# Reading the page numbers of a quad ahead of its waits in a one-core decoder step

## The chip, the core and the metric

The kernel runs on one core of a Trainium2 chip, as one launch. The metric is the device time of that launch in microseconds (us). The core has a matrix engine (PE, whose weight loads are shown apart as PEld), a vector engine (DVE), a scalar engine (ACT), GpSimd (POOL) and SyncE (SP), which here only issues transfers. SP and POOL both issue the transfers that this change is about; 16 DMA engines carry them.

## The reference

One step of a one-layer decoder, for a prompt of 512 tokens (with 16 learned tokens ahead of it) and for 8 samples of 4 new tokens each, with 2048 past tokens in a paged cache. The layer is a half-step SwiGLU feed-forward, a mixer, and a second feed-forward, each followed by a LayerNorm. Only the mixer touches what is changed:

```python
def _sample_mixer(h, cache_k, cache_v, cache_idx_k, state_ret, page_table, layer, w_in, w_out):
    q, k, v, qi, ki, wi, rq, rk, rv, g = _project(h, w_in, pos)
    ki_past = cache_idx_k[layer, page_table].reshape(B, PAST_LEN, IDX_DIM).astype(ki.dtype)
    ...
    idx, valid = _indexer_topk(qi, wi, pos, ki_all, topk)       # 256 of 2052 keys
    phys = page_table[bidx, jnp.minimum(idx // PAGE_SIZE, n_pages - 1)]
    ...
    att = _sparse_attend(q, sel(cache_k, k), sel(cache_v, v), valid)
    ret, s_new = _retention_chunk(rq, rk, rv, state_ret[layer], _log_gamma())
    out = _mixer_out(att, ret, g, w_out)
```

`page_table` is 8 samples by 16 pages of int32. A page of keys or of values is 128 tokens by 512 numbers in fp32, 256 KB.

## The kernel before

The kernel computes the sparse attention of the samples densely: it reads every key page and every value page (128 of each), masks the logits that the indexer did not choose, and multiplies all value pages by the resulting probabilities. The samples stand in two groups `g` of four. A **quad** is one page number of the sequence for the four samples of a group, so four pages of 256 KB. There are 16 quads of keys and 16 of values in each group, 64 in all.

The buffer `kv` (in the tile `dring`) has eight slots of one page. Quads of even number use slots 0 to 3 and are loaded by SP; quads of odd number use slots 4 to 7 and are loaded by POOL. Each slot has two semaphores: `kv_free{s}`, which PE counts up when it has finished with the slot, and `kv_in{s}`, which the transfer counts up when it has landed. So the load of quad n+2 begins when PE gives back the slots of quad n.

The page number is only known at run time. It lies in `pt`, a small tile in SBUF, and `page_reg` (line 232) reads it into a register with `value_load`; the register then gives the address of the transfer. In the program a read is one TENSOR_LOAD and a few register instructions, and it runs on the sequencer of the engine that issues the transfer. `load_page` (line 235) does, for one page: wait for the slot, read the number, issue the transfer. Three helpers call it four times for a quad: `key_quads` (line 242), `value_quad` (line 247) and `value_quads` (line 252).

Every engine runs its own program in order. Around the changed code these orders matter:

- **Key stage.** PE (lines 525 to 547) alternates half a tile of the input projection (16 matmuls) with one key quad (32 small matmuls). It waits for all four slots before it starts a quad. SP issues one weight load and then one key quad (lines 311 to 315), POOL only key quads (lines 1488 to 1493).
- **Value stage.** PE takes the value quads one at a time between other work (`value_pages`, line 551), and waits for each slot just before its two matmuls. First come late tiles of the projection, then eight steps `u` of the rotary embedding (lines 653 to 661): two matmuls with `rot`, some transposes (`turned_values`), one quad. Then follows the retention. In what follows the value quads of the first group have the numbers 0 to 15, those of the second group 16 and up.
- In a rotary step DVE multiplies and adds (lines 1281 and 1284) and counts up `rope_done`. POOL makes the other product, `zc` (line 1506), which DVE needs for its sum. POOL's program has value quads 3, 5 and 7, then `zc` 2 and 3, quad 9, `zc` 4 and 5, quad 11, `zc` 6 and 7, quad 13, quad 15 (lines 1502 to 1509). A `zc` waits until DVE has finished the step two before it.

Of the kernel before, what the change touches and what calls it, by code (L numbers as in the profile page):

```python
# [25 lines left out]
NPAGE = PAST // PAGE  # L26
# [38 lines left out]
@contextmanager  # L65
def loop(eng, count, steps):

    start = [(t, t.n, k) for t, k in steps]
    with eng.Fori(0, count) as i:
        for t, n, k in start:  # L70
            t.n = i * k + n
        yield i
    for t, n, k in start:
        t.n = n + count * k
# [13 lines left out]
def build(nc, x_t, wg1, wu1, wd1, wg2, wu2, wd2, w_in, w_out, k_pool, v_pool, i_pool, state, pages,  # L88
          consts, rope_tab, ret_tab, acc_tab, y_o, k_o, v_o, i_o, rp_o, rs_o):
    wgs, wus, wds = [wg1, wg2], [wu1, wu2], [wd1, wd2]  # L90
    with ExitStack() as ctx:  # L91
# [5 lines left out]
        def sem(name):  # L97
            if name not in sems:
                sems[name] = ctx.enter_context(nc.semaphore(name))
            return sems[name]  # L100
# [64 lines left out]
        kv = dring[:, 0:4096].rearrange("p (s n) -> p s n", s=8)  # L165
# [66 lines left out]
        def page_reg(eng, at):  # L232
            return eng.value_load(pt[0:1, bass.ds(at, 1)], min_val=0, max_val=k_pool.shape[0] - 1)

        def load_page(eng, s, at, pool, free):

            if free is not None:
                eng.wait_ge(free.sem, free.up())
            pg = page_reg(eng, at)
            eng.dma_start(kv[:, s, :], pool[bass.ds(pg, 1)].rearrange("a p n -> (a p) n")).then_inc(sem(f"kv_in{s}"), 16)  # L240

        def key_quads(eng, g, c, quad, free):

            for b4 in range(4):
                load_page(eng, 4 * (quad % 2) + b4, c * 4 + (4 * g + b4) * NPAGE + quad, k_pool, free[b4])

        def value_quad(eng, g, pg, free):

            for b4 in range(4):
                load_page(eng, 4 * (pg % 2) + b4, pg + (4 * g + b4) * NPAGE, v_pool, free[b4])  # L250

        def value_quads(eng, g, par, free):

            with loop(eng, NPAGE // 2, [(f, 1) for f in free]) as c:
                for b4 in range(4):
                    load_page(eng, 4 * par + b4, c * 2 + (4 * g + b4) * NPAGE + par, v_pool, free[b4])

        def index_pages(eng, pr, parts=(0, 1)):

# [12 lines left out]
        def _(sp):  # L272
# [34 lines left out]
            for j in range(2):  # L307
                weight(j, w_in[FIRST + j])
                key_quads(sp, 0, 0, 2 * j, kvf if j else [None] * 4)
            for g in range(2):  # L310
                with loop(sp, 4 - (g == 0), [(f, 1) for f in free[:2]] + [(f, 2) for f in kvf]) as i:
                    c = i + (g == 0)
                    for j in range(2):
                        weight(j, w_in[bass.ds(c * 2 + FIRST + 8 * g + j, 1)].rearrange("a p n -> (a p) n"))
                        key_quads(sp, g, c, 2 * j, kvf)
# [4 lines left out]
            sp.dma_start(v_o, z[:, V:V + 4, :]).then_inc(sem("kvi_out"), 16)  # L320
            sp.dma_start(i_o, z[0:64, KW, :]).then_inc(sem("kvi_out"), 16)
            value_quads(sp, 0, 0, kvf)
            value_quad(sp, 1, 0, kvf)
            sp.wait_ge(sem("so_full"), 1)
            sp.wait_ge(sem("w_free3"), OUT_W[3])
            for b in range(3, NB):
                sp.dma_start(st_ap(b), state[b]).then_inc(sem(f"st_in{b}"), 16)
            for pg in range(2, NPAGE - HELD + 2, 2):
                value_quad(sp, 1, pg, kvf)
            sp.wait_ge(sem("dst_full"), NB)  # L330
            for s in range(3):
                weight(s, w_out[s])
            value_quad(sp, 1, 10, kvf)
            sp.wait_ge(sem("so_att"), 1)
            sp.wait_ge(sem("st_out"), 16 * NB)
# [1122 lines left out]
        def _(pool):  # L1458
# [26 lines left out]
            for b in range(3):  # L1485
                pool.dma_start(st[:, b, :], state[b]).then_inc(sem(f"st_in{b}"), 16)
            kvf = [Tally(sem(f"kv_free{4 + b4}")) for b4 in range(4)]
            key_quads(pool, 0, 0, 1, [None] * 4)
            key_quads(pool, 0, 0, 3, kvf)
            for g in range(2):  # L1490
# [165 lines left out]
```

## Time and profile before

| what | value |
|---|---|
| median of 3 runs | 1491.59 us (1490.43 to 1493.28) |
| profiled execution, its own time | 1494.77 us |
| span of the profile | 1492.0 us |
| PE busy | 1408.1 us, 94% of the span |
| DVE, ACT, POOL busy | 554.7, 417.3, 193.3 us |
| key stage (keys' first to last regular quad) | about 553 to 715 us |
| rotary steps and the first retention block | about 791 to 840 us |
| mean DMA rate | 118 GB/s over the span |

The profile is of one execution; the 2.8 us between its span and its own time lie around the program.
### The profile page before, as it was taken

What the parts mean: (1) busy time and instruction counts of PE and PEld (TensorE: products, weight loads), DVE (VectorE), ACT (ScalarE), POOL (GpSimd) and SP (SyncE); (2) the same over time, 40 slices, a digit from 0 to 9 for tenths busy, and PEclk for the clock granted to TensorE, in tenths of its full rate; (3) what the DMA queues carried; (4) which work ended last, traced back from release to release, by engine and by line L of the source; (5) the groups of instructions that cost most, each with busy time, mean ns of one, the idle gap of its engine ahead of it and who ended that gap; (6) DMA issues with size and microseconds to landing.
All of it is one profiled execution on the core that took longest, in us unless ns stands there. A gap on an engine that the chain in (4) does not pass through costs nothing. (4 is left out here: it accounts for less than half of the span.)

```text
span 1492.0 us, 27099 instructions
## 1 busy us (share of the span) xinstructions
PE 1408.1 (94%) x10150; PEld 1218.8 (82%) x10150; DVE 554.7 (37%) x1102; ACT 417.3 (28%) x622; POOL 193.3 (13%) x309
## 2 busy tenths in 40 slices
PE   6999999999999999999998868999899999999995
PEld 6999999999987647777774445567699999999994
DVE  3232323322250348992112356452533333322224
ACT  4333333212241230101141001340734343322223
POOL 0000000033213102122104211102500000000011
PEclk9999999999999989999999978999899999999998
DMA  5222222234312328878456754601022222223321
GB/s 190 86 87 83 88 86 87 66 108 115 87 63 77 100 78 254 258 246 257 164 176 228 227 168 150 209 10 57 24 91 84 84 84 87 95 69 85 89 83 60
DMA packets 65352, 176.76 MB, mean 118 GB/s; under 512 B 9681, under 2 KB 13778, under 8 KB 65042
## 3 DMA queue, kind: packets, MB, share of 16 engines
q1 hardware_dynamic: 49874, 131.30, 27.8%
q0 software_dynamic: 14560, 40.96, 8.9%
q10 hardware_dynamic: 864, 3.80, 0.7%
q8 instruction: 31, 0.51, 0.1%
q14 instruction: 23, 0.19, 0.0%
HBM read 169.00 MB, written 7.02 MB: 118 GB/s over the span
## 5 line engine op out<-in xcount | busy, mean ns | idle before, releaser
L366 PE MATMUL ps<-x_high,w_high 128*128 128x280 f32 (+1 forms) x1408 | 414.9, 295 | 16.6 <-DVE x_low L1079 10.8
L366 PE MATMUL ps<-x_high,w_low 128*128 128x280 f32 (+1 forms) x1408 | 412.2, 293 | 0.0
L366 PE MATMUL ps<-x_low,w_high 128*128 128x280 f32 (+1 forms) x1408 | 411.9, 293 | 0.0
L1073 DVE TENSOR_TENSOR w_low<-wring,w_high 128x1024 fp32r<-128x1024 f32 (+1 forms) x136 | 163.0, 1199 | 509.6 <-ACT w_high L840 509.5
L366 PEld LDWEIGHTS ps<-x_high,w_high 128*128 128x128 f32 x1408 | 269.0, 191 | 21.7 <-issue 12.6
L366 PEld LDWEIGHTS ps<-x_low,w_high 128*128 128x128 f32 x1408 | 269.0, 191 | 0.0
L366 PEld LDWEIGHTS ps<-x_high,w_low 128*128 128x128 f32 x1408 | 268.3, 191 | 0.0
L366 PE MATMUL ps<-xbuf,wring 128*128 128x280 f32 x1056 | 262.6, 405 | 1.2 <-ACT aux L840 0.9
L840 ACT ACTIVATE w_high<-wring 128x1024 fp32r<-128x1024 f32 (+1 forms) x136 | 140.7, 1035 | 424.3 <-PE ps L366 423.4
L366 PEld LDWEIGHTS ps<-xbuf,wring 128*128 128x128 f32 x1056 | 197.5, 191 | 58.2 <-issue 10.2
L366 PE MATMUL ps<-h_high,w_low 128*128 128x280 f32 (+1 forms) x704 | 203.8, 289 | 0.0
L366 PE MATMUL ps<-h_low,w_high 128*128 128x280 f32 (+1 forms) x704 | 203.6, 289 | 0.0
L366 PE MATMUL ps<-h_high,w_high 128*128 128x280 f32 (+1 forms) x704 | 203.6, 289 | 0.0
L366 PEld LDWEIGHTS ps<-h_low,w_high 128*128 128x128 f32 x704 | 132.3, 188 | 0.0
L366 PEld LDWEIGHTS ps<-h_high,w_low 128*128 128x128 f32 x704 | 132.3, 188 | 0.0
L366 PEld LDWEIGHTS ps<-h_high,w_high 128*128 128x128 f32 x704 | 132.3, 188 | 0.0
L840 ACT ACTIVATE big<-ps 128x560 f32<-128x560 f32 (+2 forms) x37 | 23.3, 633 | 259.9 <-PE ps L366 246.0
L840 ACT ACTIVATE scr<-ps 128x560 f32<-128x560 f32 (+9 forms) x130 | 66.5, 531 | 67.2 <-PE ps L366 42.8
L840 ACT ACT_TABLE_LOAD x50 | 64.2, 1283 | 58.8 <-PE ps L366 54.0
L266 POOL DMA_DIRECT2D lg<-in_i_pool x64 | 33.2, 519 | 346.4 <-issue 346.4
L240 POOL DMA_DIRECT2D dring<-in_k_pool x64 | 35.0, 547 | 182.7 <-issue 182.7
L240 POOL DMA_DIRECT2D dring<-in_v_pool x64 | 35.1, 549 | 165.7 <-issue 164.2
(190 smaller groups left out, 1195.7 us busy)
## 6 DMA issues: line engine op xcount, KB each, us to landing
wring<-in_wg SPq DMA_DIRECT2D x44, 512.0 KB, 3.5
wring<-in_wu SPq DMA_DIRECT2D x44, 512.0 KB, 3.5
wring<-in_w_in SPq DMA_DIRECT2D x33, 512.0 KB, 4.2
wring<-in_wd SPq DMA_DIRECT2D x32, 512.0 KB, 3.6
dring<-in_k_pool POOLq DMA_DIRECT2D x64, 256.0 KB, 3.6
dring<-in_k_pool SPq DMA_DIRECT2D x64, 256.0 KB, 3.3
dring<-in_v_pool POOLq DMA_DIRECT2D x64, 256.0 KB, 4.0
dring<-in_v_pool SPq DMA_DIRECT2D x64, 256.0 KB, 3.8
```

The lines of the kernel that those rows point to most:

```text
L240: eng.dma_start(kv[:, s, :], pool[bass.ds(pg, 1)].rearrange("a p n -> (a p) n")).then_inc(sem(f"kv_in{s}"), 16)
L266: eng.dma_start(kis[pr // 2][64 * b2:64 * b2 + 64, pr % 2, bass.ds(i * (4 * PAGE) + j * PAGE, PAGE)], i_pool[bass.ds(pg, 1)].rearrange("a ...
L366: return nc.tensor.matmul(out, lhs, rhs, start=start, stop=stop, **kw)
L840: return nc.scalar.activation(out, in_, func, **kw)
L1073: v.tensor_tensor(wl[:, to, 0:n], w4[:, s, 0:n], wh[:, to, 0:n].bitcast(F32), ALU.subtract) \
```

## The change

The four reads of a quad are put into one list ahead of the four waits; after them come, for each page, the wait for its slot and the transfer. The transfers, their order, their slots and their semaphores are the same. The three callers hand a list of four positions to one helper.

```diff
-        def load_page(eng, s, at, pool, free):
-
-            if free is not None:
-                eng.wait_ge(free.sem, free.up())
-            pg = page_reg(eng, at)
-            eng.dma_start(kv[:, s, :], pool[bass.ds(pg, 1)].rearrange("a p n -> (a p) n")).then_inc(sem(f"kv_in{s}"), 16)
+        def load_quad(eng, s0, ats, pool, free):
+
+            regs = [page_reg(eng, at) for at in ats]
+            for b4, pg in enumerate(regs):
+                if free[b4] is not None:
+                    eng.wait_ge(free[b4].sem, free[b4].up())
+                eng.dma_start(kv[:, s0 + b4, :], pool[bass.ds(pg, 1)].rearrange("a p n -> (a p) n")) \
+                    .then_inc(sem(f"kv_in{s0 + b4}"), 16)
 
         def key_quads(eng, g, c, quad, free):
 
-            for b4 in range(4):
-                load_page(eng, 4 * (quad % 2) + b4, c * 4 + (4 * g + b4) * NPAGE + quad, k_pool, free[b4])
+            load_quad(eng, 4 * (quad % 2), [c * 4 + (4 * g + b4) * NPAGE + quad for b4 in range(4)], k_pool, free)
 
         def value_quad(eng, g, pg, free):
 
-            for b4 in range(4):
-                load_page(eng, 4 * (pg % 2) + b4, pg + (4 * g + b4) * NPAGE, v_pool, free[b4])
+            load_quad(eng, 4 * (pg % 2), [pg + (4 * g + b4) * NPAGE for b4 in range(4)], v_pool, free)
 
         def value_quads(eng, g, par, free):
 
             with loop(eng, NPAGE // 2, [(f, 1) for f in free]) as c:
-                for b4 in range(4):
-                    load_page(eng, 4 * par + b4, c * 2 + (4 * g + b4) * NPAGE + par, v_pool, free[b4])
+                load_quad(eng, 4 * par, [c * 2 + (4 * g + b4) * NPAGE + par for b4 in range(4)], v_pool, free)
```

SP in the key loop, one quad, before (TENSOR_LOAD is the read, ISA are register instructions and the waits they carry):

```order
L233 ISA [waits kv_free0]
L233 TENSOR_LOAD pt
L233 ISA x2
L240 ISA
L240 DMA dring<-in_k_pool 128x512
L233 ISA [waits kv_free1]
L233 TENSOR_LOAD pt
L233 ISA x2
L240 ISA
L240 DMA dring<-in_k_pool 128x512
```

The same quad on SP after the change, up to its second transfer:

```order
L233 TENSOR_LOAD pt
L233 ISA x3
L233 TENSOR_LOAD pt
L233 ISA x3
L233 TENSOR_LOAD pt
L233 ISA x2
L240 REGISTER_ALU
L241 ISA [waits kv_free0]
L241 DMA dring<-in_k_pool 128x512
L241 ISA [waits kv_free1]
L241 DMA dring<-in_k_pool 128x512
```

Each read stood behind the wait for its own slot; now all of them stand ahead of the first wait, and between a slot's wait and its transfer no read is left.

POOL in the rotary steps, the products `zc` and the quad behind them, before:

```order
L1506 TENSOR_TENSOR scr<-big,scr 128x560 [waits rope_done] x2
L233 TENSOR_LOAD pt [waits kv_free4]
L233 ISA x2
L240 ISA
L240 DMA dring<-in_v_pool 128x512
L233 TENSOR_LOAD pt [waits kv_free5]
L233 ISA x2
L240 ISA
L240 DMA dring<-in_v_pool 128x512
```

And after the change:

```order
L1505 TENSOR_TENSOR scr<-big,scr 128x560 [waits rope_done] x2
L233 TENSOR_LOAD pt
L233 ISA x2
L233 TENSOR_LOAD pt
L233 ISA x2
L233 TENSOR_LOAD pt
L233 ISA x2
L233 TENSOR_LOAD pt
L233 ISA x2
L241 ISA [waits kv_free4]
L241 DMA dring<-in_v_pool 128x512
L241 ISA [waits kv_free5]
```

The reads are ahead of the slots' waits here too, but they still stand behind the two products and their wait for `rope_done`. On PE, DVE and ACT nothing is moved.

## Rows read from the trace of the kernel before

**Rows 1.** The page: the chain that ended last, shares of the span.

```profile
PE 28%; DVE 2%; ACT 2%; issue 0%; POOL 0%; ACTq 0%
```

**Rows 2.** Waits of PE: who it waited for, us in total, times, longest.

```profile
PE ps L366 <- DMA dring<-in_v_pool: 7.4, 11, 1.3
PE ps L366 <- DMA dring<-in_k_pool: 4.9, 6, 1.6
```

**Rows 3.** PE in time, key stage: start, us, operation, [idle before <-releaser].

```profile
578.85 1.08 PE L366 MATMUL ps<-dring,big 128*32 128x128 f32 x32 [0.44 <-DMA dring<-in_k_pool]
...
583.83 1.08 PE L366 MATMUL ps<-dring,big 128*32 128x128 f32 x32
```

**Rows 4.** PE in time, value stage, 792 to 840 us.

```profile
792.20 0.60 PE L369 MATMUL ps<-cst,big 128*128 128x128 f32 x4
...
800.54 1.21 PE L366 MATMUL ps<-big,cst 128*128 128x280 f32 x4
...
802.55 1.06 PE L366 MATMUL ps<-dring,lg 128*32 128x512 f32 x8
...
807.17 0.60 PE L369 MATMUL ps<-cst,big 128*16 128x128 f32 x4
...
813.58 1.21 PE L366 MATMUL ps<-big,cst 128*128 128x280 f32 x4
...
820.21 0.60 PE L369 MATMUL ps<-cst,big 128*128 128x128 f32 x4
...
825.93 1.21 PE L366 MATMUL ps<-big,cst 128*128 128x280 f32 x4
...
827.95 2.83 PE L366 MATMUL ps<-dring,lg 128*32 128x512 f32 x8
...
834.32 0.60 PE L369 MATMUL ps<-cst,big 128*128 128x128 f32 x4
...
839.12 1.06 PE L366 MATMUL ps<-aux,spare 32*32 32x512 f32 x8
```

**Rows 5.** Line 233, the read: count, duration in ns min/median/max.

```profile
L233 SPq TENSOR_LOAD <-pt x160: 262/272/1681, 464.1 to 952.2; - x160
```

**Rows 6.** SP in time: a key quad; a weight load; state loads, which need no read.

```profile
565.29 3.87 SPq L240 DMA_DIRECT2D dring<-in_k_pool  x4
569.43 0.33 SPq L279 DMA_DIRECT2D wring<-in_w_in  x1
...
840.24 1.79 SPq L327 DMA_DIRECT2D lg<-in_state  x4
```

**Rows 7.** POOL in time: state loads without a read; a key quad's first and last transfer.

```profile
490.71 1.65 POOL L1486 DMA_DIRECT2D dring<-in_state  x3
...
570.74 0.55 POOL L240 DMA_DIRECT2D dring<-in_k_pool  x1 [6.05 <-issue]
...
574.47 0.55 POOL L240 DMA_DIRECT2D dring<-in_k_pool  x1 [0.69 <-issue]
```

**Rows 8.** Page, transfers: KB each, median us from issue to landing.

```profile
dring<-in_v_pool POOLq DMA_DIRECT2D x64, 256.0 KB, 4.0
```

**Rows 9.** Stretches: us; busy by engine; PEclk, DMA share, GB/s.

```profile
553.00:715.00 162.00, 156.87 (x1524) 118.31 (x1523) 116.62 (x326) 14.39 (x23) 33.88 (x62) 1.00 0.80 250
791.10:839.20 48.10, 40.67 (x188) 16.50 (x188) 15.21 (x22) 7.50 (x12) 20.23 (x28) 1.00 0.76 239
...
795.00:800.00 5.00, 2.58 (x6) 0.41 (x6) 0.00 (x0) 0.00 (x0) 2.19 (x3) 1.00 1.00 362
```

**Rows 10.** SP in time, value stage: quad 6.

```profile
791.19 4.00 SPq L240 DMA_DIRECT2D dring<-in_v_pool  x4
```

**Rows 11.** POOL in time, value stage: `zc` 3 and the last transfer of quad 9; quad 15.

```profile
803.39 1.36 POOL L1506 TENSOR_TENSOR scr<-big,scr 128x560 f32<-128x560 f32 x1 [5.57 <-DVE big L1284]
...
808.27 0.55 POOL L240 DMA_DIRECT2D dring<-in_v_pool  x1 [0.61 <-issue]
...
830.51 0.55 POOL L240 DMA_DIRECT2D dring<-in_v_pool  x1 [5.21 <-issue]
```

## The prediction, made before the changed kernel ran

> **What bounds the kernel now.** I read the page first. PE is busy for 1408.1 of 1492.0 us, and the chain that ended last is PE's where it names an engine at length [rows 1]; it starts only after the mixer, so for the mixer I read PE's waits instead. Two of them name the pages: 7.4 us in 11 waits for value pages and 4.9 us in 6 waits for key pages [rows 2]. These are the only places where an earlier page can help. Then I read PE in order of time, because a wait is only idle time beyond the modelled end of a matmul.
>
> In the key stage a quad starts 4.98 us after the one before when nothing is late (578.85 to 583.83), and the late one shows 0.44 us of idle time [rows 3]. Idle time and lateness agree there, since PE waits once for four slots. In the value stage they do not. A quad whose pages are there takes 1.0 us (1.06 in the row, 0.06 of it overlap with the next) [rows 4]. The distances between its neighbours say what each late quad really cost:
>
> - quad 6: other work ends at 792.80, the next step starts at 800.54: 7.7 us less 1.0 is 6.7 late;
> - quad 9: 807.77 to 813.58: 5.8 less 1.0, 4.8 late;
> - quad 12: 820.81 to 825.93: 5.1 less 1.0, 4.1 late;
> - quad 13: one row of 2.83: 1.8 late;
> - quad 15: 834.92 to 839.12: 4.2 less 1.0, 3.2 late [rows 4].
>
> Together 20.6 us, nearly three times what the waits name. With the 4.9 us of the key stage, 25.5 us is all that the pages cost PE.
>
> **What a read costs and where it stands.** The read itself is 272 ns [rows 5], but its register instructions count too. One issue lasts SP 0.33 us, and four key pages take it 3.87: (3.87 - 0.33) / 3 = 1.18 us from page to page. Four state loads, which read nothing, take 1.79: (1.79 - 0.33) / 3 = 0.49 us apart [rows 6]. So a read costs SP 0.69 us. POOL's key pages are (574.47 - 570.74) / 3 = 1.24 us apart and its state loads 1.65 / 3 = 0.55 [rows 7]; with some 0.05 for the wait I take 0.60 as the new distance, and 0.6 us for a read. The Trainium skill (DMA: Bandwidth & Descriptors, "Latency and other measured facts") puts the floor of a tensor_load at about 600 ns; the trace has 272 for the instruction and about 600 only with all that belongs to the read, so the measurement is used. By the page's figure, as an estimate, with the other 0.4 us on top, a quad would gain 4.0 us on SP instead of 2.8.
>
> No instruction goes and none is added of weight: 256 reads and 256 page loads stay. What changes is where the reads lie. If the queue reaches the quad before the slots are free, all four reads lie in its wait, and the last transfer of a quad starts 4 x 0.69 = 2.8 us sooner on SP and 4 x 0.6 = 2.4 us sooner on POOL. If it arrives late, the sum of reads and issues is the same: the last transfer starts when it did and the first three reads later than before, 1.8 us on POOL and 2.1 on SP.
>
> **Key stage.** SP's work per two quads is four reads (2.8), four issues (2.0) and a weight load (about 0.6), 5.4 us of a period of 9.96; POOL's is 4.8. Both wait for the slots, so all reads are hidden, and the slack of 2.4 us and more is above the longest wait, 1.6 [rows 2]. DMA stands at 0.80 of its time here [rows 9]; 162 us less 5 asks for 0.83. All six waits go: 4.9 us, and with the rounding of the neighbours 5.0. Moving a quad's transfers up also brings SP's weight loads forward, which hides nothing and costs nothing, since PE names no wait for them. Bounds: 3 (if crowding keeps the two smallest waits and half of another) and 5.5.
>
> **Value stage, quad by quad.** SP's quad 6 is issued as soon as PE gives back the slots, 4 transfers in 4.00 us [rows 10], and SP has nothing else to do before it; quad 12 likewise. Their reads get hidden. POOL's quads 9 and 13 are another matter. The product `zc` 3 starts at 803.39, when DVE has released it, and the last transfer of quad 9 starts at 808.27 [rows 11]. The slots were free by 803.6, with the end of the quad of 802.55 [rows 4]. POOL's sequencer can't pass the product's wait, so the four reads are behind it before and after: 4 x 0.55 + 4 x 0.6 = 4.6 us either way. The gain there is nil. Quad 13 stands behind `zc` 7 in the same way. Quad 15 has no product ahead of it: POOL idles 5.21 us before it [rows 11], so its reads are hidden.
>
> How much of 2.8 or 2.4 us reaches PE is set by the transfers. A page lands 4.0 us after its issue on POOL at the median [rows 8], and in the stretch from 795 to 800, with quads 6 and 7 on the way, the DMA engines were at 1.00 of their time and 362 GB/s [rows 9]. That is 262144 / 362000 = 0.72 us per page, 5.8 us for two quads.
>
> - Quad 6: SP's transfers would start at 791.19 - 0.69 = 790.5, the last at 792.0, before POOL's. Its last page had started at 791.19 + 4.00 - 0.33 = 794.9 [rows 10] and landed about 1 us before 800.54. At 0.72 us per page, with some of POOL's between, it now lands near 795.9: 4.0 us saved of 6.7 (bounds 2.8 and 6.7).
> - Quad 9: 0 of 4.8. PE's step and DVE's release of `zc` 3 move up together with quad 6, so nothing is lost of the 4.0.
> - Quads 12 and 13 together: quad 12 could be 2.8 to 4.1 sooner, but quad 13 then becomes the late one. It hangs on `zc` 7, not on quad 12, and only its landing is less crowded. I take 2.0 of the two quads' 5.9 (bounds 0 and 4.1).
> - Quad 15: 2.4 us sooner by its issue, of 3.2 late, but two quads then land together. I take 1.5 (bounds 0 and 2.4).
>
> Sum 7.5. A check: the engines were at 0.76 over 48.1 us [rows 9], which is 36.6 us of full work, so the stretch can't shrink by more than 11.5 us at this efficiency. 7.5 asks for a share of 0.90.
>
> After 840 us PE waits for the retention's vector work, which no page holds up, and in the attention and feed-forward behind it no wait names a page at length; what PE gains by then stays gained, as each later load waits for PE and moves with it.
>
> **The sum.** 5.0 + 7.5 = 12.5 us. The profiled execution took 1494.77 us (span 1492.0), so it would take 1482.3. It stands 3.2 above the median of the runs; 1491.59 - 12.5 = 1479.1, and I predict 1479.
>
> **The rivals.**
>
> 1. *The value stage gives nothing.* The two queues share the 16 engines, and these are full at just the late places (362 GB/s at 1.00). Earlier issue then only makes a longer line, and with POOL's products ahead of quads 9 and 13 the stage ends when it did. For it: the full stretch. Against it: the mean share of 0.76, and the 4 us over which SP's four transfers of quad 6 are spread. Time: 1491.6 - 5.0 = 1486.6. The Trainium skill (Trainium Kernel Development and Optimization, "Key Constraints") says that transfers from SP, ACT and POOL run on the same 16 engines and interleave, and that issuing from several engines saves issue time alone; the rows show that issue time is what is late in part of the quads.
> 2. *All that the transfers allow.* PE's stalls in the value stage shrink until the engines are full: 11.5 us, with 5.0 from the keys. Time 1475.1. For it: less crowding for POOL's late quads, once SP's pages are out of the way. Against it: the products ahead of two quads.
> 3. *No effect.* The waits are kept up by landing time (4.0 us of about 8.5 from slot to landing), and what is saved in issue is given back in crowding, in both stages. Time 1491. Against it: in the key stage the share is 0.80 and a page's landing is no longer than in the value stage.
> 4. *Slower: the first page is held back by reads that nothing hides.* Place: the late quads of the value stage, where PE takes slot after slot, and POOL arrives behind its products. There three more reads stand ahead of the first transfer, 3 x 0.55 = 1.65 us, and the four transfers then come in a burst. If each of the five late quads lands 1.65 us later, and the key stage still gains 5.0, the sum is 8.2 - 5.0 = 3.2 slower, 1494.8. It decides from the point at which more than three quads are so exposed and the last page, not only the first, lands later. Against it: only quads 9 and 13 arrive late, and their last transfer is issued at the same time as before.
> 5. *The change doesn't do what it says*, because a read is put back behind a wait when the program is built. The order of the instructions shows all four ahead of the first wait; I give this nothing of its own.
>
> **How the numbers follow.** Forecast 0.55, rival 1 0.20, rival 2 0.13, rival 3 0.07, rival 4 0.05. About 0.2%, 3 us, is what a measurement of this kernel can tell from no change. The forecast and rivals 1 and 2 are faster by more: 0.88. No effect 0.07, slower 0.05. The bounds of the terms give gains from 3 + 2.8 = 5.8 to 5.5 + 11.5 = 17; with rival 1 inside and some room for transfers that run better than 362 GB/s, the range is 1472 to 1487.
>
> **What would show it.** After the change: no wait of PE of more than 0.3 us for key pages, and key quads 4.98 us apart throughout; SP's four transfers of a quad in about 1.8 us (3 x 0.49 + 0.33) and POOL's 0.55 to 0.65 apart; quad 9's last transfer still about 4.9 us after the start of `zc` 3; quads 9 and 13 still late, quad 6 late by under 3 us; a DMA share near 0.9 between the first rotary step and quad 15. The prediction is wrong if the waits for key pages remain, if quad 9 stops being late, or if the stretch of 48.1 us does not shrink by 4 to 11 us.

## The result: about 6 us faster, half of what was forecast

| what | before | after |
|---|---|---|
| median of 16 runs each, side by side | 1493.6 us (1490.43 to 1497.8) | 1487.82 us (1483.94 to 1491.0) |
| ratio of the times | | 0.996, 95% interval 0.9952 to 0.9968 |
| profiled execution, its own time | 1494.77 us | 1489.0 us |
| span of that profile | 1492.0 us | 1487.3 us |

The change gains 5.8 us; a later comparison gave 7.6. The forecast was 12.5 us and its range ended at 1487, just short of the time measured. The number nearest to it is that of the first rival, 1486.6.

Both profiles divide the program at the same places: up to the first key quad (553.4 and 553.5 us), from there to the last (160.30 us before, 154.43 after), the last key quad to the first rotary matmul (77.4 and 76.9), from there to the end of quad 15 (47.96 and 49.65), and the rest (652.9 and 652.8). So the whole gain shown lies in the key stage, and **the value stage, which was to give 7.5 us, gave nothing in this pair of profiles**.

The waits of PE after the change, in us in total, times, longest:

```profile
PE ps L365 <- DMA dring<-in_v_pool: 9.5, 7, 2.4
```

No wait for `in_k_pool` is left, where [rows 2] had 4.9 us in 6. The wait for value pages has grown from 7.4 to 9.5 and its longest from 1.3 to 2.4. PE in time, in the key stage (start, us, operation), answers [rows 3]:

```profile
578.45 1.08 PE L365 MATMUL ps<-dring,big 128*32 128x128 f32 x32
583.43 1.08 PE L365 MATMUL ps<-dring,big 128*32 128x128 f32 x32
```

The distance is 4.98 us, and it is so from quad to quad: 154.43 us from the first of the 32 to the last.

The value stage, PE in time, answers [rows 4]. A quad is eight matmuls of `dring,lg`; `big,cst` is the `rot` step that follows it.

```profile
784.87 1.21 PE L365 MATMUL ps<-big,cst 128*128 128x280 f32 x4
785.92 0.60 PE L368 MATMUL ps<-cst,big 128*128 128x128 f32 x4
786.97 1.58 PE L365 MATMUL ps<-dring,lg 128*32 128x512 f32 x4 [0.44 <-DMA dring<-in_v_pool]
790.72 1.04 PE L365 MATMUL ps<-dring,lg 128*32 128x512 f32 x2 [2.18 <-DMA dring<-in_v_pool]
792.01 1.92 PE L365 MATMUL ps<-dring,lg 128*32 128x512 f32 x2 [0.25 <-DMA dring<-in_v_pool]
793.86 1.98 PE L365 MATMUL ps<-big,cst 128*128 128x280 f32 x4
...
801.26 0.60 PE L368 MATMUL ps<-cst,big 128*16 128x128 f32 x4
804.16 1.02 PE L365 MATMUL ps<-dring,lg 128*32 128x512 f32 x2 [2.30 <-DMA dring<-in_v_pool]
807.62 3.97 PE L365 MATMUL ps<-dring,lg 128*32 128x512 f32 x6 [2.44 <-DMA dring<-in_v_pool]
811.52 1.69 PE L365 MATMUL ps<-big,cst 128*128 128x280 f32 x4
...
824.01 1.98 PE L365 MATMUL ps<-dring,lg 128*32 128x512 f32 x4 [0.50 <-DMA dring<-in_v_pool]
827.41 2.05 PE L365 MATMUL ps<-dring,lg 128*32 128x512 f32 x4 [1.42 <-DMA dring<-in_v_pool]
829.39 0.61 PE L368 MATMUL ps<-cst,big 128*16 128x128 f32 x4
```

By the reckoning of the prediction, quad 6 is 793.86 - 786.52 - 1.0 = 6.3 us late (6.7 before), and quad 9 is 811.52 - 801.86 - 1.0 = 8.7 late (4.8 before). In quad 6 the third slot, not the first, is what PE waits for. Were the transfers issued as forecast? SP's quad 6 and POOL's `zc` 3 with quad 9, in time:

```profile
784.26 1.99 SPq L241 DMA_DIRECT2D dring<-in_v_pool  x4
```

```profile
797.48 1.36 POOL L1505 TENSOR_TENSOR scr<-big,scr 128x560 f32<-128x560 f32 x1 [8.19 <-DVE big L1283]
800.25 2.33 POOL L241 DMA_DIRECT2D dring<-in_v_pool  x4 [1.41 <-issue]
```

They were. SP's four take 1.99 us where they took 4.00 [rows 10], 0.55 us apart. POOL's are 0.59 apart, and the last one starts 4.55 us after `zc` 3, 4.88 before [rows 11]. What changed is how long they take to land. Transfers of before and of after, for quads 6 and 7 and then for quads 9 and 10 (KB each, median us from issue to landing):

```profile
dring<-in_v_pool SPq DMA_DIRECT2D x4, 256.0 KB, 3.9
dring<-in_v_pool POOLq DMA_DIRECT2D x4, 256.0 KB, 4.5
...
dring<-in_v_pool POOLq DMA_DIRECT2D x4, 256.0 KB, 3.4
dring<-in_v_pool SPq DMA_DIRECT2D x4, 256.0 KB, 3.7
```

```profile
dring<-in_v_pool SPq DMA_DIRECT2D x4, 256.0 KB, 3.9
dring<-in_v_pool POOLq DMA_DIRECT2D x4, 256.0 KB, 5.7
...
dring<-in_v_pool POOLq DMA_DIRECT2D x4, 256.0 KB, 7.0
dring<-in_v_pool SPq DMA_DIRECT2D x4, 256.0 KB, 7.9
```

The landings of the single pages say it more sharply. In quad 6, SP's pages land 2.6, 2.6, 5.3 and 6.1 us after their issue, since POOL's four pages of quad 7 are issued between 785.57 and 787.36, right behind SP's third (785.40). Before, they took 2.7, 3.9, 4.0 and 4.7. What each queue moved from 788 to 792 us, while SP's last two pages of quad 6 and POOL's four of quad 7 were on their way (packets, MB, share of the engines):

```profile
q0 software_dynamic: 295, 0.98, 64.7%
q1 hardware_dynamic: 280, 0.51, 34.5%
```

In quads 9 and 10 eight pages are issued within 1.9 us (800.25 to 802.11), and the last lands 8.4 us later, at 810.54; in the two other profiles it takes 7.1 and 6.4 us. Eight pages at the 0.72 us of the prediction are 5.8 us of this.

Stretches after (us; busy by engine, PEclk, DMA share, GB/s):

```profile
553.00:715.00 162.00, 162.00 (x1549) 122.72 (x1548) 116.58 (x326) 14.97 (x24) 38.97 (x68) 1.00 0.82 262
784.87:834.53 49.66, 40.13 (x185) 17.07 (x181) 16.24 (x22) 7.49 (x12) 19.25 (x26) 0.90 0.67 224
...
806.00:807.00 1.00, 0.00 (x0) 0.00 (x0) 0.00 (x0) 0.00 (x0) 0.02 (x1) 0.50 1.00 395
807.00:808.00 1.00, 0.38 (x1) 0.18 (x2) 0.00 (x0) 0.00 (x0) 0.55 (x1) 0.50 0.40 154
808.00:809.00 1.00, 1.00 (x3) 0.18 (x2) 0.00 (x0) 0.00 (x0) 0.04 (x1) 0.50 0.28 92
```

The share of the DMA engines fell from 0.76 [rows 9] to 0.67, where 0.90 was forecast. The rows of single microseconds show the engines full while PE stands idle, and then at 0.40 and 0.28. All slots were filled at once and come free at once, so little new is on its way by then. But five of the eight pages land only between 808.55 and 810.54, so their last pieces do not come at the full rate of the engines either: the trace has only two DMA packets under way at a time from 807.9 to 808.4. Why is not shown.

The rows also show a granted clock of half speed, 1.2 GHz. It lasts from 805.7 to 812.5, after PE's wait, and there is another such stretch from 792.0 to 795.5. In the profile of before that the prediction used, the same steps were at full clock; two later profiles of before have half speed for 3.4 us each in them (from 795.0 and from 794.8).

### The profile page after: what moved, and what is told of

It reads as the page before. It is cut to its first block and busy times, and to the rows that moved or that the text cites. A ratio compares the mean times of both kernels' runs of the same rounds, so it can differ in the third digit from the quotient of the medians.

```text
span 1487.3 us, 27099 instructions
## 1 busy us (share of the span) xinstructions
PE 1405.3 (94%) x10150; PEld 1216.6 (82%) x10150; DVE 556.1 (37%) x1102; ACT 417.2 (28%) x622; POOL 193.6 (13%) x309
## 5 line engine op out<-in xcount | busy, mean ns | idle before, releaser
L365 PE MATMUL ps<-dring,lg 128*32 128x512 f32 x256 | 47.9, 664 | 9.5 <-DMA dring<-in_v_pool 9.5
```

The source lines that it names most:

```text
L365: return nc.tensor.matmul(out, lhs, rhs, start=start, stop=stop, **kw)
```

## The experiments

**Lateness** below is the prediction's measure, the distance between a quad's neighbours less what a punctual quad takes; its values and the prediction's agree within 0.3 us. **Stretch** is the time from the first rotary matmul to the end of quad 15. Both come from one profile each, the ratio from timed runs beside the kernel before, on the same chip.

| kernel | ratio (95% interval) | stretch | late: quads 6, 9, 12, 13, 15 |
|---|---|---|---|
| before, mean of 3 profiles | 1 | 49.4 | 7.3, 5.2, 4.5, 1.3, 4.5 |
| after, mean of 3 profiles | 0.996; 0.9947 (0.9932 to 0.9962) | 48.4 | 6.7, 7.6, 1.5, 5.0, 0 |
| keys only, two runs | 0.9983; 0.9974 | 49.6; 51.3 | 6.8, 5.1, 4.0, 1.7, 5.2; 8.0, 5.1, 4.9, 1.0, 5.2 |
| values only | 0.9985 | 47.7 | 7.0, 5.1, 1.7, 5.2, 0 |
| keys and SP's values | 0.994 (0.9924 to 0.9956) | 45.7 | 5.0, 6.3, 1.7, 5.2, 0 |
| keys and POOL's values | 0.9967 (0.9954 to 0.9981) | 48.4 | 8.1, 5.0, 2.2, 3.8, 0.6 |
| half pages, after; before | one run each | 38.6; 41.8 | 3.3, 4.0, 0, 3.8, 0; 5.3, 3.4, 2.7, 1.5, 2.3 |
| POOL's reads ahead of the products | 0.9919 (0.9904 to 0.9934) | 44.9 | 6.6, 5.1, 1.4, 3.4, 1.2 |
| filler matmuls | 0.9961 (0.9946 to 0.9977) | 49.2 | not comparable |
| slots split 3 to 1 | 0.9894 (0.9879 to 0.9909) | 40.7 | 3.1, 1.2, 1.5, 0.8, 0 |
| all numbers ahead | 0.991 (0.9895 to 0.9925) | 37.2 | 0.8, 3.3, 1.7, 3.6, 0, and quad 4: 3.3 |
| the same, read earlier | 0.9931 (0.9915 to 0.9947) | 41.3 | 5.1, 4.3, 1.5, 3.7, 0 |
| split, numbers ahead in SP | 0.9935 (0.9921 to 0.9949) | 34.2 | 0.9, 1.8, 0.8, 0.6, 0, and quad 4: 11.2 |
| split, SP's numbers between weights | 0.988 (0.9864 to 0.9895) | 37.4 | 4.1, 1.5, 0.9, 0.6, 0 |

**Each half of the change alone.** The helper that waits, reads and issues page by page is kept for one kind of page. Keys only, against the kernel before (the cuts that follow are against the changed kernel):

```diff
         def key_quads(eng, g, c, quad, free):
-            for b4 in range(4):
-                load_page(eng, 4 * (quad % 2) + b4, c * 4 + (4 * g + b4) * NPAGE + quad, k_pool, free[b4])
+            load_quad(eng, 4 * (quad % 2), [c * 4 + (4 * g + b4) * NPAGE + quad for b4 in range(4)], k_pool, free)
```

> Only the key quads read their four numbers ahead; value quads are as before. Theory A (the key stage gives all, the value stage gives a little back): about 5.5 to 6 us faster than before, thus 1 to 2 us faster than the full change; key quads 4.98 us apart, and from the first rotary matmul to the end of value quad 15 about 48 us, as before. Rival (the value stage gives its share too): only 4 to 5 us faster than before and slower than the full change.

> Only the value quads read their four numbers ahead; key quads are as before. Theory A: the waits for key pages stay at about 5 us, the stretch from the first rotary matmul to the end of value quad 15 is 49 to 50 us against 48.0, and the whole is within 2 us of before, or slower. Rival: 1 to 3 us faster than before.

Keys only took 1490.72 us beside 1494.15, and 1490.72 beside 1494.6 when it was run again:

> Key quads alone read ahead, beside the full change on the same chip. If the value stage gives nothing (or takes a little), this is within 1.5 us of the full change and some 5 us faster than before. If the value quads give their share, it is 2.5 us or more slower than the full change, as the two separate runs so far suggest.

Beside that second run the whole change took 1487.01 us. So the key part gives 3.4 to 3.9 us by the medians (2.5 to 3.9 by the ratios) and the value part 3.3 by itself (1490.84 beside 1494.15; 2.2 by the ratio, 0.9973 to 0.9998) and 3.7 on top of the keys. Together they are what the whole gives, within the intervals. Theory A of the two expectations, under which the keys alone would be faster than the whole, is refuted. The profile of values only shows where its part lies: quads 12, 13 and 15 are 6.9 us late instead of 10.4, quads 6 and 9 as late as ever (7.0 and 5.1; quad 9 is taken up again below); its key stage, in which nothing was changed, took 158.48 us, within what before shows.

**How far one profile can be trusted.** To size the value stage the two kernels were profiled again.

> The full change once more, for its profile: how much of quad 9's 8.8 us of lateness is of one execution. If reading ahead causes it, it is again above 7 us; if it is chance, it is about 5 us, as in the kernel with value quads alone.

> The full change, timed beside the run with the keys alone: 5 to 6 us faster than before. Its profile, the third: quad 9 late by 7 us or more again, quad 15 not late, the stretch from the first rotary matmul to the end of quad 15 between 47 and 50 us.

> The kernel before once more, for its profile: key quads' first to last 159 to 161 us, the stretch from the first rotary matmul to the end of quad 15. If it is about 48, reading ahead in the value stage gave nothing; if it is 50 or more, as in the two runs with the keys alone (49.6 and 51.3), the first profile was a lucky one and the value stage gave 2 to 3 us.

> As the run ahead of it, a third profile of the kernel before: the same two readings of 48 against 50 us or more.

Before's three key stages took 160.30, 159.34 and 157.50 us, and its stretches 47.96, 48.96 and 51.38. After's took 154.43 each time, and 49.65, 47.60 and 47.95. The profile on which the prediction rests had the longest key stage and the shortest stretch of the three. By the means the key stage gains 4.6 us and the stretch 1.0. The stretch gains 1.6 if the two profiles with the keys alone (49.6, 51.3) are counted with before's and the one with the values alone (47.7) with after's. The timed runs above give the value quads 2.2 to 3.7 us. That the value stage gave nothing is thus true of the first pair only; it gave between 1 and 4 us, and not 7.5.

**Is it the transfers?** Value pages are loaded with only 256 of their 512 columns; the rest of each slot keeps old contents.

```diff
...
+                n = 256 if pool is v_pool else 512
-                eng.dma_start(kv[:, s0 + b4, :], pool[bass.ds(pg, 1)].rearrange("a p n -> (a p) n")) \
+                eng.dma_start(kv[:, s0 + b4, 0:n], pool[bass.ds(pg, 1)].rearrange("a p n -> (a p) n")[:, 0:n]) \
```

> The full change, and of each value page only the first 256 of 512 columns are loaded (the other half of the values is left out). If the shared transfers are what holds the value stage (crowding), the stretch from the first rotary matmul to the end of quad 15 falls from 49.7 us to 36 or less, and quad 6 is hardly late; if POOL's place behind its products holds it, quads 9 and 13 stay late by 3 us or more and the stretch stays above 38 us.

> Key quads read ahead, value quads as before, and of each value page only the first 256 of 512 columns are loaded (the other half of the values is left out). With the transfers halved only issue is left as the limit. Crowding theory: here reading ahead would have paid, so this stretch is 5 us or more longer than that of the same kernel with value quads read ahead. If both stretches are within 1 us, the place of the reads is of no account even without crowding.

The second has the keys' reads ahead and the values' reads as before. The times were 1477.83 and 1480.24 us, beside 1494.15. The two stretches:

```profile
784.00:823.00 39.00, 34.86 (x185) 15.78 (x186) 14.92 (x19) 8.00 (x14) 19.27 (x26) 1.00 0.46 139
```

```profile
785.00:826.80 41.80, 38.02 (x191) 16.27 (x184) 15.20 (x22) 7.50 (x12) 19.18 (x27) 1.00 0.46 136
```

Half the bytes shorten the stretch of after by 9.8 us, from 48.4: the transfers are what holds most of it. With the DMA engines at 0.46, the reads ahead are worth 3.2 us of the stretch, and quad 6 gives 2.0 of them; at full size it is 1.0 to 1.6, and quad 6 gives 0.6 by the means of before and after. That points to crowding as what takes away the gain, but it is one profile each, the second expectation asked for 5 us or more, and the three stretches of before alone differ by 3.4. And crowding isn't all: even with half pages quad 6 is 3.3 late, and quads 9 and 13 are 4.0 and 3.8, and these two are behind POOL's products.

**Which queue crowds which.** Only SP's value quads, or only POOL's, are read ahead; the other queue stays paced by its reads.

```diff
-            load_quad(eng, 4 * (pg % 2), [pg + (4 * g + b4) * NPAGE for b4 in range(4)], v_pool, free)
+            (paced_quad if pg % 2 else load_quad)(eng, 4 * (pg % 2), [pg + (4 * g + b4) * NPAGE for b4 in range(4)], v_pool, free)
```

> Key quads read ahead; of the value quads only SP's (even) read ahead, POOL's are as before. If SP's quads crowd POOL's late ones, quad 12 is under 2 us late, but quad 9 is above 6 and quad 13 above 4, and quad 15 stays late by 3 us: the stretch is 49 us or more, the slowest of the variants. If there is no crowding, quads 9 and 13 are late as before (5 and 2 us) and the stretch is under 46 us.

> Key quads read ahead; of the value quads only POOL's (odd) read ahead, SP's are as before. Crowding theory: quad 9 is back at 5 us and quad 13 at 2, quad 12 stays at 4, quad 15 is not late: the stretch is 45 to 46.5 us, and the kernel 1.5 to 3 us faster than the full change. If POOL's own reads before the first transfer make quads 9 and 13 late, they stay at 7 and 5.

The expectation for the first failed: it was to be slower than the whole change and took 1485.82 us, beside 1494.6. Transfers of quads 9 and 10 in it:

```profile
dring<-in_v_pool POOLq DMA_DIRECT2D x4, 256.0 KB, 4.6
dring<-in_v_pool SPq DMA_DIRECT2D x4, 256.0 KB, 4.7
```

With POOL's pages 1.14 us apart, a page takes 4.6 or 4.7 us at the median instead of 7.0 and 7.9, and quad 9 is 6.3 late instead of 7.6 in the mean. Quad 6 is 5.0 late instead of 6.7, by far the least of the full-size kernels with even and odd quads on different queues and no more than a quad's numbers ahead. With POOL ahead and SP paced it is 8.1, no more than in one profile of before.

The expectation for the second failed too. It was to be 1.5 to 3 us faster than the whole change, with a stretch of 45 to 46.5 us; it took 1489.22 us, beside 1494.6 and the whole change's 1487.01, with a stretch of 48.4. Quad 9 was back at 5.0, as expected, but quad 13 stayed at 3.8 where 2 was expected.

Read together: POOL's quad 7, when it comes in a burst, costs quad 6 some 2 us, for PE needs quad 7 only after quad 6 and a `rot` step, yet its pages get the larger share of the engines; and SP's quad 10, issued with it, costs quad 9 in a like way.

The lateness of quad 9 goes with its head start, from POOL's first transfer to SP's first of quad 10. It is 0.2 us in all three profiles of after (quad 9 late by 8.8, 7.1 and 6.9), 2.2 before (5.0), 1.2 with SP paced (5.0) and 1.6 with POOL paced (6.3; its last page is issued 1.1 us later for the pacing). With values only it is 1.3, and quad 9 is 5.1 late: there `zc` 3 happened to start 1.2 us ahead of PE's next `rot` instead of 0.2, because PE's steps just before it ran at half clock (`rot` 2.24 us instead of 1.21).

The Trainium skill (DMA: Bandwidth & Descriptors, "Issuing engines are not separate DMA queues") says that transfers begun by SP, ACT and GpSimd interleave on the same 16 engines and that using several only saves the issuing sequencer's time. The landings agree, and add what it means here: SP's last page of quad 10 lands at 810.54 and POOL's last of quad 9 at 809.63, although the latter was needed a whole step sooner.

**POOL's reads ahead of its products.** What the prediction had named as the reason for quad 9: a product's wait can't be passed.

```diff
...
             for u in range(2, 8):
+                if u % 2 == 0:
+                    regs = [page_reg(pool, 7 + u + b4 * NPAGE) for b4 in range(4)]
                 pool.wait_ge(sem("rope_done"), u - 1)
                 ...
                 if u % 2:
-                    value_quad(pool, 0, 6 + u, kvf)
+                    load_quad(pool, 4, None, v_pool, kvf, regs)
```

> The full change, and POOL reads the numbers of value quads 9, 11 and 13 also ahead of the products zc and their wait. If POOL's place behind the products is what keeps quads 9 and 13 late, their last transfer starts 2.2 us sooner after the product (about 2.6 us after the start of zc 3 instead of 4.6) and each is about 2 us less late: 3 to 4 us faster than the full change. If shared transfers alone keep them late, the lateness moves to the next quads and the time stays within 1 us of the full change.

1482.92 us beside 1495.5. POOL in time:

```profile
797.59 1.36 POOL L1507 TENSOR_TENSOR scr<-big,scr 128x560 f32<-128x560 f32 x1 [6.55 <-DVE big L1283]
798.90 2.20 POOL L241 DMA_DIRECT2D dring<-in_v_pool  x4
```

The first transfer starts 1.31 us after `zc` 3 instead of 2.77, the head start over quad 10 is 1.7 us, quad 9 is 5.1 late instead of 7.6, and the stretch is 3.5 us shorter than after's mean. So the three more reads ahead of the first transfer do harm, and mostly by eating up the head start: with values only the first transfer came as late after the product as in after (2.77), but 1.3 us ahead of SP's, and quad 9 was 5.1 late as well.

**Is it the clock?** Unused matmuls fill PE's waits: ten before the third slot of quad 6, eight before each of the first two of quad 9. The added wait ahead of quad 9 keeps them from writing where results are still being copied out.

```diff
+                    if n == 9:
+                        pe.wait_ge(sem("tr_done"), 3)
                     for b4 in range(4):
+                        for _ in range({(6, 2): 10, (9, 0): 8, (9, 1): 8}.get((n, b4), 0)):
+                            mm(ps[:, 3 if n == 6 else 2, 0:HALF], c("rot"), z[:, V, 0:HALF])
```

> The full change, with matmuls added that nothing uses: 10 ahead of the third slot of value quad 6 and 8 ahead of each of the first two slots of quad 9, about 2 us each, so that PE is not idle in one piece there. If the low clock in the stretch costs time, the clock stays at full speed there and the stretch is 1 to 3 us shorter although PE does more; if it costs nothing, the time stays or rises by up to 2 us.

1489.43 us beside 1495.5. The stretch, at full clock throughout, is no shorter:

```profile
784.90:834.10 49.20, 47.07 (x236) 25.39 (x232) 16.12 (x21) 7.49 (x12) 19.26 (x26) 1.00 0.65 225
```

In the first profile of after the half clock did cost: the `rot` matmuls at 793.86 took 1.98 us instead of 1.21 and those at 811.52 took 1.69, and the pair of page matmuls ahead of each took about 1.9 (792.01) instead of 1.0 (804.16). Together that is some 3 us, an estimate from these rows. But the filler can't tell what full clock is worth, for it was longer than the waits. Its ten matmuls in quad 6 took 4.98 us where some 2 were expected, and PE came to the third slot at 794.34, when the last page of the quad had been in for 1.6 us (792.69). In quad 9 PE took the last three slots from 811.21, 2.0 us after the last page (809.22). So the share of the clock stays open.

**Give each quad's pages both queues.** SP loads three slots and POOL one of every value quad of the first group, in PE's order.

```diff
...
-            value_quads(sp, 0, 0, kvf)
...
+            with loop(sp, NPAGE // 2, [(t, 1) for t in slot.values()]) as c:
+                for par in range(2):
+                    load_part(sp, c, par, (0, 1, 2), slot)
...
-                if u % 2:
-                    value_quad(pool, 0, 6 + u, kvf)
+                load_part(pool, (6 + u) // 2, u % 2, (3,), slot)
...
```

> The full change, but in the first group of values SP loads three slots of every quad and POOL one, so both queues work on the quad that is needed next and POOL reads one number where it read four. If crowding by the quad after the next is a cause, quad 6 is 2 us or more less late, and the stretch to the end of quad 15 falls from 49.7 to 44 us or less (8 steps at about 3.6 us and the rest): 5 us faster than the full change or more. If the plain rate of the engines is the limit, quad 6 stays 6 us late and the gain is under 2 us.

1478.64 us beside 1495.5, the time forecast for the change itself. The transfers of the stretch's start (quad 6, and POOL's page of quad 7) and the stretch:

```profile
dring<-in_v_pool SPq DMA_DIRECT2D x3, 256.0 KB, 2.7
dring<-in_v_pool POOLq DMA_DIRECT2D x2, 256.0 KB, 3.6
...
785.03:825.70 40.67, 36.87 (x185) 16.72 (x181) 14.63 (x22) 7.49 (x12) 13.79 (x16) 1.00 0.85 269
```

A page lands sooner, the share rises to 0.85, and quads 6, 9, 12, 13 and 15 are 6.6 us late in all instead of 20.8 in after's mean. New small delays appear at quads 8, 10, 11 and 14 (2.0, 1.5, 1.1 and 2.8), so 14.0 of the 20.8 us are left. The bytes and the DMA engines are the same as after's. What differs is that the queues hardly work on two quads at once, that POOL has one read between products instead of four, and that POOL's queue, with its larger packets, carries one page in four instead of one in two. This run doesn't separate the three.

**Reads further ahead.** The numbers of the later value quads are read at one place, behind the issue of quads 2 and 3: with the split by SP alone, for quads 4 to 15; with even and odd quads by both SP and POOL, each for its own.

> The 3:1 split of the value quads over SP and POOL, and SP reads all numbers of quads 4 to 15 of the first group before the wait ahead of quad 4, so that it only waits and issues in the rotary steps. If SP's reads (3 x 0.69 of about 3.5 us per quad) still limit the split kernel, quads 8 to 14 are less than 1 us late each and the stretch falls from 40.7 to 36 us or less: 3 to 5 us faster than the split alone. If the transfers limit it (0.84 of their time), the gain is under 2 us.

> Even quads on SP and odd on POOL as in the full change, but the numbers of all value quads from 4 and 5 to 15 are read before the stage, by both. If place of the reads is what is left, it beats the kernel with POOL's reads ahead of the products (stretch 44.9 us) by 2 us or more. If crowding between the even and the odd quad is what is left, quad 6 stays above 6 us late, quad 9 at 5, and the stretch is 43 to 46 us.

The second, on SP:

```diff
-            value_quads(sp, 0, 0, kvf)
+            value_quad(sp, 0, 0, kvf)
+            value_quad(sp, 0, 2, kvf)
+            ahead = {pg: quad_regs(sp, pg) for pg in range(4, NPAGE, 2)}
+            for pg in ahead:
+                load_quad(sp, 0, None, v_pool, kvf, ahead[pg])
```

With the split, SP's 36 reads at once held quad 4 back (1484.01 us, beside 1493.87); its waits, where quad 4's is the longest:

```profile
PE ps L390 <- DMA dring<-in_v_pool: 8.8, 3, 7.6
```

With even and odd quads it was 1480.21, and quad 4 was 3.3 late. The last two move the reads to where SP waits for room for its last weights. Without the split POOL's go to its wait ahead of quad 3; with it POOL reads as in the plain split, and SP reads the numbers of quads 13 to 15 behind quad 3. SP's part with the split:

```diff
+            ahead = {}
             for j in range(8):
                 weight(j % 4, w_in[RV + j])
+                for pg in {4: (4, 5, 6), 5: (7, 8, 9), 6: (10, 11, 12)}.get(j, ()):
+                    ahead[pg] = part_regs(sp, pg // 2, pg % 2, (0, 1, 2))
```

> As the kernel with all value numbers of quads 4 to 15 read ahead, but read where the queues idle long before: SP between its last weight loads (8 reads, 5.5 us, in each of three gaps of 7.5 us and more), POOL in its long wait ahead of quad 3. The quad 4 that was 3.3 us late is no longer late, the rotary stretch stays near 37 us: 3 us faster than that kernel, near 1477. If the stretch goes back to 44 us or more, its 37.2 came from the delay of quad 4, which let the pages of quads 6 and 7 come early.

> The 3:1 split with SP's numbers read between its last weight loads (9 reads in each gap). If the 34.2 us of the rotary stretch was bought with quad 4's 11.2 us of lateness, the stretch goes back to 38 to 41 us and the time is about 1476 to 1478.6, little better than the plain split. If the early numbers alone made it, it stays at 34 to 36 us and the time falls to about 1473.

Without the split that took 1482.87 us, no better than 1480.21, the intervals overlapping: quad 4 is punctual, and quad 6 is 5.1 late instead of 0.8. That fits the second half of its expectation: the wait at quad 4 had given the later quads time, and without it the crowding comes back at quad 6. With the split it took 1475.99 us beside 1493.24, the best of the study:

```profile
PE ps L392 <- DMA dring<-in_v_pool: 3.3, 4, 1.8
...
784.91:822.35 37.44, 34.16 (x184) 16.21 (x180) 14.83 (x22) 7.50 (x12) 13.73 (x16) 1.00 0.90 298
```

The share is 0.90, which the prediction had asked of the change, at a stretch of 37.44 us. Its interval (0.9864 to 0.9895) overlaps that of the plain split, so a gain of the early reads over the split alone is likely but not shown.

## Why the prediction was wrong, step by step

- **Cost and place of a read**: right. SP's transfers are 0.55 us apart (0.49 forecast) and POOL's 0.59 (0.60), and no read is left between them.
- **Key stage, 5.0 us**: right. Every wait went and the quads are 4.98 us apart. It is 5.9 us against the profile of before that was used, 4.6 against the mean of three, and 3.4 and 3.9 in the timed runs with the keys alone.
- **Quad 6, 4.0 us of 6.7: the step that failed.** It gave 0.4 in the profiled pair and 0.6 in the means. The working let SP's pages land at 0.72 us each "with some of POOL's between". But POOL's four pages of quad 7 are bunched as well, and POOL's queue moved 0.98 MB to SP's 0.51 while both had pages on the way, so SP's third and fourth pages took 5.3 and 6.1 us. With half pages quad 6 gains 2.0 us, and with POOL paced 2.3 (7.3 less 5.0).
- **Quad 9, 0 us: failed in the other direction.** "The gain there is nil", said the working, as the last transfer starts at the same time after the product; that is nearly so (4.55 and 4.88 us). But the first starts 1.4 us later after the product, and SP's quad 10, which had begun 2.2 us behind it and been spread over 3.7, now falls into the same 1.9 us. Quad 9 became 2.4 us later in the means. The fourth rival had named the first half of this (three more reads ahead of the first transfer, then a burst), at the right quad. Its condition, more than three quads so exposed, was not met, and the sum stayed a gain.
- **Quads 12, 13 and 15, 3.5 us together**: right. They went from 10.4 to 6.5 in the means, 3.9 us, and quad 13 became the late one, as foreseen.
- **The sum.** Of 12.5 us, quad 6 gave 3.4 too little and quad 9 took 2.4: 6.7 is left. Measured were 5.8 and 7.6. By the means the quads' lateness fell by 2.0 us and the stretch by 1.0. In the first profile of after the lateness and the `rot` steps also hold some 3 us of half clock, a term that the sum did not have. The sign that the prediction had set for itself came: the stretch did not shrink by 4 to 11 us. Quad 6, which was to be late by under 3 us, is 6.7 late.
- **The share of 0.90 that the sum asked for** was the warning: it takes transfers that are spread evenly over the stretch, and the change bunches them (0.67 to 0.70 in the three profiles of after).
- **First rival, 1486.6**: nearest in time and right on the engines being full at the late places. Not right that nothing is gained: the value quads alone are 3.3 us faster. That its number is so near is in part luck, as the key part gave less than its 5.0 and the value part more than its nothing. It would have deserved more than the forecast. **Second rival**: no. **Third**: half of its reason, that saved issue time is given back in landing time, is what happened at quad 6, though not with keys.

What stays open: how much of the stretch in after is the low clock, what holds the last pieces of the eight pages when most engines are idle, how much of the split's gain comes from POOL's queue carrying fewer pages, and why before's own profiles differ by 3.4 us in the stretch. Holding SP's quad 10 back until quad 9 is on its way, by a semaphore, wasn't tried.

## What to carry to other kernels

When two queues load consecutive buffers, a saved issue of theirs starts both bursts together, and the one needed first lands with the one needed later: price it as all pages in flight at the engines' rate, not as one queue's, and look at what each queue moves, since the shares needn't be equal. Spread each buffer that is waited for over both queues in the consumer's order, rather than buffer by buffer. Reads on an engine that also computes belong ahead of the compute's wait, and a batch of them belongs where the queue is waiting anyway.

## What the runs showed of the hardware

- A 256 KB page lands 2.6 us after its issue when few are in flight, and 8.4, 7.1 and 6.4 us (three profiles) as the last of eight issued within 1.9 us, with the engines at up to 395 GB/s.
- The queues of SP and POOL do not share the DMA engines equally. With pages of the same size on the way in both, POOL's moved 0.98 MB against 0.51 in 4 us behind quad 6, in 239 packets of 4 KB and 250 of 2 KB. Behind quad 9 it was 1.00 MB against 0.83 in 5.5 us (802 to 807.5), so the share is not fixed.
- A sequencer read isn't always 272 ns: in after some reads of SP took 0.9 to 1.15 us at 746 to 751 us, while the outputs of keys and values, issued from 743.2 us, were being written. That place is ahead of the value stage and cost nothing here, but it puts a price on batches of reads there.
- One addition of DVE took 2.34 us instead of 0.74, beside POOL's transfers of quad 9 and its product (after, DVE in time; the row ahead of it is of the usual length):

```profile
799.66 0.74 DVE L1283 TENSOR_TENSOR big<-scr 128x560 f32<-128x560 f32 x1
...
802.24 2.34 DVE L1283 TENSOR_TENSOR big<-scr 128x560 f32<-128x560 f32 x1
```

Its cause was not tested.
